# A transformer step on one core: sample attention by pairs of sequences, up projection in five groups of 424 columns

### What does this kernel compute?

```
# sample attention; keys and values lie in pages and are gathered by page_table
past = tuple(c[i][page_table].reshape((Bs, past_len) + c.shape[3:]) for c in (cache_k, cache_v, cache_kidx))
logits = einsum('btngd,btknd->btngk', qg, k_sel) * (HD_A ** -0.5) + bias
p = softmax(where(valid, logits, -inf))
o = einsum('btngk,btknd->btngd', p, v_sel)
# FFN
u = h @ W['ffn_up'][i]                        # (2048 + 64, 1024) @ (1024, 5632), float32
gate_pre, val = u[..., :D_FF], u[..., D_FF:]
gate = causal_dwconv(concat([ffn0, gate_pre]), ffn_conv_w, ffn_conv_b)
out = (gelu(gate) * val) @ W['ffn_down'][i]
```

### Which lines change?

Sample attention takes two sequences at a time: sequence x of a pair has the 64 rows from 64x on, so that its logits and its V products go to one half of the output partitions; the mask matmul, the exponential and the transposes of the weights are done once for both. K and V have four buffers each, and four sequences of both are gathered before the phase's loop starts. To make room, the scratch of the indexer lies over these buffers, and the copy of the spread matrix moves ahead. The up projection takes groups of 424 columns (the last has 416); the last gate group holds the end of the prompt and the 64 sample tokens and is copied in two parts. In the input projection the first norm waits for its gain alone.

```diff
-            sp.dma_start(gain, norm_mix.partition_broadcast(P)).then_inc(par, 16)
+            sp.dma_start(gain, norm_mix.partition_broadcast(P)).then_inc(gain_ld, 16)
...
-            dve.wait_ge(par, 48)
+            dve.wait_ge(gain_ld, 16)
             norm(0)
...
-        groups = [(g * 512, 512) for g in range(4)] + [(SEQ, TS)]
+        WIDE = 424
+        groups = [(g * WIDE, min(WIDE, NT - g * WIDE)) for g in range(5)]
...
+                        n = min(m, SEQ - at)
+                        op = act.activation(gpre[:, b, 2 + at:2 + at + n], src[:, 0:n], ACT.Copy)
+                        if n < m:
+                            op = act.activation(gprs[:, b, :, 2:W1], src[:, n:m].rearrange("p (b t) -> p b t", t=DEC_SEQ), ACT.Copy)
...
-        raw = keep("raw", [P, 2, R * D])
-        kp = keep("kp", [P, 2, R, P])
+        PAIRS = DEC_BATCH // 2
+        kraw = keep("kraw", [P, 4, R * P])
+        v = keep("v", [P, 4, R * P])
...
-                    gather_cache(pool, "cache_k", kraw, 0, k_ld)
-                    for b in range(2):
-                        pool.wait_ge(*pe_s.at(f"T{2 + b}_{GR - 1}", 0))
+                    pool.wait_ge(*pe_s.at(f"T3_{GR - 1}", 0))
+                    pool.wait_ge(*vec_s.at("sp", 0))
+                    for b in range(4):
+                        gather_cache(pool, "cache_k", kraw[:, b, :], b, k_ld[b])
+                    pool.wait_ge(*pe_s.at(f"S{len(chunks) - 1}_1", 0))
+                    for b in range(4):
                         gather_cache(pool, "cache_v", v[:, b, :], b, v_ld[b])
...
-            PG = [list(range(8 * g, 8 * g + 8)) for g in range(R // 8)] + [[R]]
+            PG = [list(range(4 * g, 4 * g + 4)) for g in range(R // 4)] + [[R]]
...
+                    for p in range(PAIRS):
...
+                            for lo, n in parts:
+                                for x in range(2):
+                                    b = 2 * p + x
+                                    keys = kTn[:, b * DEC_SEQ:(b + 1) * DEC_SEQ] if lo else kT[:, x, at:at + n]
+                                    pe.matmul(out[64 * x:64 * x + 64, lo:lo + n], Q[:, b, :, :].rearrange("p h s -> p (h s)"), keys, start=True, stop=False, skip_group_check=True)
+                                mm = pe.matmul(out[:, lo:lo + n], spread[:, 2 * p:2 * p + 2, :].rearrange("p b r -> p (b r)"), msk[:, at + lo:at + lo + n], start=False, stop=True, skip_group_check=True)
...
+                        if p + 1 < PAIRS:
+                            for b in (2 * p + 2, 2 * p + 3):
+                                turn_keys(b)
...
-                                        mm = pe.transpose(pb[4 + bank][:, x * TS:(x + 1) * TS], lg[:, r:PAST:R], ident[0:TS, 0:TS])
+                                        mm = pe.transpose(pb[4 + bank][:, x * P:(x + 1) * P], lg[:, r:PAST:R], ident)
...
-                                        mm = pe.matmul(pb[6][0:TS, 0:P], PT[:, bank, x, :], v[:, b % 2, r * P:(r + 1) * P], start=r == 0, stop=False)
+                                            mm = pe.matmul(pb[6][rows, 0:P], PT[:, bank, j, rows], v[:, b % 4, r * P:(r + 1) * P], start=r == 0, stop=False, skip_group_check=True)
...
+                        act.activation(lg[:, :], lg[:, :], ACT.Exp, bias=neg[:, :], accum_out=tot[:, :]).then_inc(*act_s.step(f"E{p}"))
```

More of the change, by code:

```diff
@@ L746, in _ @@
                         pe(f"T{n - 1}")
+                    if n == 0:
+                        dve.wait_ge(par, 32)
                     for q in range(2):
@@ L1121, in body @@
                         act.wait_ge(*pe_s.at(f"g{b}{g}", i))
[L1122 to L1127, removed]
+                        at, m = groups[g]
+                        src = ps[:, bank_of[b, "g", g], 0:m]
+                        n = min(m, SEQ - at)
+                        op = act.activation(gpre[:, b, 2 + at:2 + at + n], src[:, 0:n], ACT.Copy)
+                        if n < m:
+                            op = act.activation(gprs[:, b, :, 2:W1], src[:, n:m].rearrange("p (b t) -> p b t", t=DEC_SEQ), ACT.Copy)
+                        op.then_inc(*act_s.step(f"g{b}{g}"))
                     act.wait_ge(*vec_s.at(f"c{b}5", i))
@@ L3406, in attention_sample @@
         spread = keep("spread", [TS, DEC_BATCH, TS], BF16)
-        raw = keep("raw", [P, 2, R * D])
-        kp = keep("kp", [P, 2, R, P])
-        kraw = raw[:, :, :].rearrange("p a x -> p (a x)")
-        v = kp[:, :, :, :].rearrange("p a r d -> p a (r d)")
-        k_ld, v_ld = outer.enter_context(nc.semaphore("as_k_loaded")), [outer.enter_context(nc.semaphore(f"as_v_loaded{k}")) for k in range(2)]
+        PAIRS = DEC_BATCH // 2
+        kraw = keep("kraw", [P, 4, R * P])
+        v = keep("v", [P, 4, R * P])
+        kp = kraw[:, 0:2, :].rearrange("p a (r d) -> p a r d", d=P)
+        raw = kraw[:, 2, :].rearrange("p (a x) -> p a x", a=2)
+        k_ld, v_ld = [[outer.enter_context(nc.semaphore(f"as_{x}_loaded{k}")) for k in range(4)] for x in "kv"]
         cache_rows = lambda name: t[name].rearrange("n (q r) d -> (n q) (r d)", q=4)
@@ L3428, in attention_sample @@
             kin = sb("kin", [TS, 2, D])
-            qid = sb("qid", [TS, 4, 2, D])
+            qid = kraw[0:TS, 3, 0:512].rearrange("p (h a d) -> p h a d", h=4, a=2)
             eps = sb("eps", [TS, 1])
@@ L3432, in attention_sample @@
             kiN = sb("kiN", [P, 4, DEC_SEQ])
-            kiT = sb("kiT", [P, 4, PAST])
-            rl = sb("rl", [P, 2, 2, 512])
+            kiT = v
             wi2 = sb("wi2", [P, 4])
@@ L3439, in attention_sample @@
             tie = ctx.enter_context(nc.sbuf_tensor("ai_tie", [TS, L], BF16))
+            nth_at = nc.sbuf_base
             seen = nth = sb("nth", [TS, L])
-            spread_raw = sb("spread_raw", [TS, DEC_BATCH, TS])
+            rl = nc.alloc_sbuf_tensor_at("ai_rl", [P, 2, 2, 512], F32, offset=-(-nth_at // 32) * 32)
+            spread_raw = kraw[0:TS, 3, 512:1024].rearrange("p (b r) -> p b r", b=DEC_BATCH)
             halves = sb("halves", [TS, SEARCH_BITS + 1])
@@ L3465, in attention_sample @@
             act_s = steps_of("act", ["sq", "std", "Q", "k", "Qi"] + [f"T{p}_{g}" for p in range(4) for g in range(GR)] + [f"R{c}_{k}" for c, _ in enumerate(chunks) for k in range(2)] + [f"t{r}" for r in range(1, 32)])
-            vec_s = steps_of("vec", ["ss", "r", "nq", "nk", "ni", "gq", "gi", "qid", "wi"] + [f"A{c}" for c, _ in enumerate(chunks)]
+            vec_s = steps_of("vec", ["ss", "r", "nq", "nk", "ni", "gq", "gi", "qid", "wi", "sp"] + [f"A{c}" for c, _ in enumerate(chunks)]
                              + ["M"] + ["t0", "m0", "u0s", "u0"] + [f"{k}{r}" for r in range(1, 32) for k in ("t", "a", "m", "u") + (("v",) if r == 8 else ())]
-                             + ["fU", "f1", "fd", "fv", "fz", "fs", "fr", "f2", "fn", "eq", "nt", "ex", "no", "mk", "sp"])
+                             + ["fU", "f1", "fd", "fv", "fz", "fs", "fr", "f2", "fn", "eq", "nt", "ex", "no", "mk"])
             pool_s = steps_of("pool", [f"kp{b}" for b in range(DEC_BATCH)])
@@ L3653, in _ @@
                     op.then_inc(*vec_s.step("wi"))
+                    dve.tensor_copy(spread[:, :, :], spread_raw[:, :, :]).then_inc(*vec_s.step("sp"))
                     for c, (at, m) in enumerate(chunks):
@@ L3731, in attention_sample @@
             FAR = PAST - P
[L3732 to L3739, removed]
+            B = sb("B", [P, P + DEC_SEQ])
+            kT = sb("kT", [P, 2, PAST])
+            lg = sb("lg", [P, L])
+            PT = sb("PT", [P, 2, 4, P])
+            mxs = sb("mxs", [P, 9])
+            neg = sb("neg", [P, 1])
+            tot = sb("tot", [P, 1])
+            o_sb = sb("o", [P, 2, D])
             o_all = sb("o_all", [TS, 512])
@@ L3757, in attention_sample @@
             pv = [("P", 0)] + [x for g in range(n_pg) for x in ([("P", g + 1)] if g + 1 < n_pg else []) + [("V", g)]]
[L3759 to L3762, removed]
+            turns = lambda p, first, by: [f"T{b}_{g}" for b in (2 * p, 2 * p + 1) for g in range(first, GR, by)] if p < PAIRS else []
+            pe_s = steps_of("pe", turns(0, 0, 1) + [x for p in range(PAIRS) for x in [f"L{p}_{c}" for c in range(NC_)] + turns(p + 1, 0, 1) + [f"{k}{p}_{g}" for k, g in pv]] + ["oT"])
+            act_s = steps_of("act", turns(0, 0, 2) + [x for p in range(PAIRS) for x in [f"E{p}"] + turns(p + 1, 0, 2) + [f"e{p}_{g}" for g in range(n_pg)]] + ["oT"])
+            vec_s = steps_of("vec", turns(0, 1, 2) + [x for p in range(PAIRS) for x in [f"L{p}_{c}" for c in range(NC_)] + [f"ng{p}"] + turns(p + 1, 1, 2) + [f"rc{p}", f"o{p}"]])
             block = nc.Block()
@@ L3766, in _ @@
                 def _(sp):
[L3767 to L3771, removed]
+                    for x in range(2):
                         for h in range(NH):
-                            sp.dma_start(t["oas"][b * DEC_SEQ:(b + 1) * DEC_SEQ, h * D:(h + 1) * D], o_sb[h * DEC_SEQ:(h + 1) * DEC_SEQ, b % 2, :]).then_inc(o_st[b % 2], 16)
```

(162 more changed lines are left out.)

5 lines of the change are left out of this document (2 added, 3 removed).

### What does the profiler show before the change?

One profiled execution on the slowest core, in us unless ns is written; L12 is line 12 of the kernel. 1 busy time (PEld: TensorE's weight loads), 2 busy tenths in 40 slices (PEclk: granted clock), 3 DMA queues, 4 the chain that ended last, 5 costly groups with the idle time before them and its releaser, 6 DMA issues. The chain is left out here.

```text
span 5398.5 us, 70275 instructions
## 1 busy us (share of the span) xinstructions
PE 4423.6 (82%) x26224; PEld 3566.5 (66%) x26224; DVE 2547.6 (47%) x5267; ACT 1961.0 (36%) x3332; POOL 379.1 (7%) x579
## 2 busy tenths in 40 slices
PE   7778949999965487566561889799999999899999
PEld 7657848888854254343430557588888888688787
DVE  4889816777655456787427323322222222212232
ACT  3667623333333465778444223211111111111143
POOL 1111140000000110000110001000000000000000
PEclk9889969999977688778785879899999999999999
DMA  5342330000001210000120316511111110634221
GB/s 182 100 135 67 95 63 13 13 17 13 7 10 27 85 38 25 3 4 4 41 78 16 126 64 202 171 32 48 48 38 42 48 48 24 218 105 167 94 74 59
DMA packets 339161, 357.08 MB, mean 66 GB/s; under 512 B 147611, under 2 KB 284553, under 8 KB 332553
## 3 DMA queue, kind: packets, MB, share of 16 engines
q1 hardware_dynamic: 292537, 180.39, 12.2%
q0 software_dynamic: 46416, 173.92, 9.5%
HBM read 233.18 MB, written 122.19 MB: 66 GB/s over the span
## 5 line engine op out<-in xcount | busy, mean ns | idle before, releaser
L1094 PE MATMUL fu_ps<-fu_h_hi,fu_w_lo 128*128 128x512 f32 (+1 forms) x1760 | 653.3, 371 | 32.5 <-DVE fu_h_lo L1151 31.0
L1095 PE MATMUL fu_ps<-fu_h_lo,fu_w_hi 128*128 128x512 f32 (+1 forms) x1760 | 652.2, 371 | 0.0
L1096 PE MATMUL fu_ps<-fu_h_hi,fu_w_hi 128*128 128x512 f32 (+1 forms) x1760 | 651.0, 370 | 0.0
L1334 PE MATMUL fd_ps<-fd_w_lo,fd_a_hi 128*128 128x512 f32 (+1 forms) x1088 | 427.6, 393 | 21.7 <-DVE fd_w_lo L1465 18.2
L1335 PE MATMUL fd_ps<-fd_w_hi,fd_a_lo 128*128 128x512 f32 (+1 forms) x1088 | 425.5, 391 | 0.0
L1336 PE MATMUL fd_ps<-fd_w_hi,fd_a_hi 128*128 128x512 f32 (+1 forms) x1088 | 425.2, 391 | 0.0
L1094 PEld LDWEIGHTS fu_ps<-fu_h_hi,fu_w_lo 128*128 128x128 f32 x1760 | 336.1, 191 | 92.0 <-issue 34.0
L1096 PEld LDWEIGHTS fu_ps<-fu_h_hi,fu_w_hi 128*128 128x128 f32 x1760 | 335.6, 191 | 57.0
L1095 PEld LDWEIGHTS fu_ps<-fu_h_lo,fu_w_hi 128*128 128x128 f32 x1760 | 336.0, 191 | 56.5
L1127 ACT ACTIVATE fu_gpre<-fu_ps 128x512 f32<-128x512 f32 x88 | 52.5, 599 | 719.4 <-PE fu_ps L1096 719.3
L3014 PE MATMUL ap_ps<-ident,ap_lg 128*128 128x128 f32 x1088 | 197.9, 331 | 113.8 <-ACT ap_lg L3093 73.3
(11 more groups left out here) (595 smaller groups left out, 9342.4 us busy)
## 6 DMA issues: line engine op xcount, KB each, us to landing
fd_x<-x SPq DMA_DIRECT2D x48, 512.0 KB, 4.6
aT<-fu_gate POOLq DMA_DIRECT2D x22, 1056.0 KB, 8.0
fu_w_raw<-in_ffn_up SPq DMA_DIRECT2D x44, 512.0 KB, 5.4
fd_a<-aT SPq DMA_DIRECT2D x32, 704.0 KB, 4.8
x<-fd_x POOLq DMA_DIRECT2D x32, 512.0 KB, 3.0
fd_w_raw<-in_ffn_down SPq DMA_DIRECT2D x10, 1024.0 KB, 12.4
zT<-pi_zc POOLq DMA_DIRECT2D x44, 212.0 KB, 2.2
za<-pi_za POOLq DMA_DIRECT2D x16, 546.0 KB, 3.1
```

The costliest lines, as they stand in the source:

```text
L1094: pe.matmul(out, wl, hh, start=(k == 0), stop=False)
L1095: pe.matmul(out, wh, hl, start=False, stop=False)
L1096: mm = pe.matmul(out, wh, hh, start=False, stop=(k == KD - 1))
L1334: pe.matmul(out, a_hi[:, s, k, 0:n], w_lo[:, k, cols], start=first, stop=False)
```

### What were the times without the change?

| what | value |
|---|---|
| median of three runs | 5396.5 us (5395.92 to 5400.29) |
| profiled execution | 5400.06 us, span 5398.5 us |
| TensorE busy | 4423.6 us (82%) |
| VectorE, ScalarE busy | 2547.6 us (47%), 1961.0 us (36%) |
| sample attention, its loop over sequences | about 2937 to 3235 us of the span, granted clock 0.84 |
| up projection | about 3487 to 4589 us of the span, granted clock 0.99 in its middle |

### Did it help?

Change in run time: -3.5%.

The changed kernel takes 5209.51 us (5207.9 to 5212.47) where the kernel before takes 5398.14 us on the same chip: the ratio is 0.9649, with a 95% interval of 0.9637 to 0.966. That is 189 us less; the forecast was 156 us less, and the time lies 2.5 us under the range that was given.

The account below looks back on a forecast made before the run. TensorE was taken to bound both main stretches touched; 76 + 35 + 30 + 10 - 3 + 8 = 156 us off 5396.5 gave 5240 us, range 5212 to 5272, with chance 0.96 of being faster.

Parts of the forecast that it names:

- Up projection: Up projection: 424-column matmuls about 190 ns apart, 22.8 us a half instead of 24.47; 76 us less over 44 halves.
- Logits: Sample attention: a pair overlaps one pass and shares the mask, about 0.9 us of 2.66 a chunk, 30 us in all.
- V products and transposes of the weights: Sample attention: a pair's V products cost 7 us instead of 14, transposes halve from 64 to 32; 35 us in all.
- The exponential: Sample attention: one exponential for two sequences blocks evacuations less; 10 us, an estimate.
- Start: Kernel start: VectorE stands until 22.89 us for a constant the first norm doesn't need; about 8 us come forward.
- the three terms in the loop: Sample attention's loop: logits 30 us, V products with transposes of the weights 35 us, exponential 10 us less.
- The stores at the end: End of sample attention's loop: more small stores give back 3 us.

### Why was the prediction right in its direction and too small?

**The main cause.** The kernel became 189 us faster because TensorE, busy for 251.3 of 298 us of sample attention's loop before and for 979.6 of 980 us in the middle of the up projection, was given shorter work in both: the loop lost 106 us (306.0 to 199.6 us) and the up projection 78 us (1120.2 to 1042.5 us). About half of the loop's gain comes from pairs whose matmuls write to different halves of the output partitions and run at the same time. With the logits of a pair put back on one half alone the kernel took 5256.80 us, with the V products put back alone 5258.98 us, against 5231.02 us of the changed kernel on the same chip: 25.8 and 28.0 us are the halves' own share (25 us each between the loop's first matmul and the output projection's). The other half of the loop's gain is put down to what is done once a pair, the mask, the transposes of the weights and the stop for the exponential; that is read from the traces, and no run put it back alone.

**Up projection: right.** The prediction took the distance of 424-column matmuls as 190 ns from the input projection's rows and forecast 76 us; the traces show 77.7. With 512 and 64 columns put back alone the kernel took 5311.62 us, 80.6 us more. What was saved is the narrow group: its 64-column matmuls stood 108 ns apart (2.59 us for 24), though the difference between 512 and 424 columns (228 and 190 ns) says 0.43 ns a column, about 28 ns for 64. The Trainium skill, in "TensorE: Matmul & The Clock Gate", section "LDWEIGHTS (loading the stationary operand)", gives a weight load as its columns divided by 1.2 in ns, which makes an estimated 107 ns for 128 columns; the 108 ns between the narrow matmuls, each with a load of 128 columns, agree. No run changed the load alone, so that it sets this distance is not shown.

**Logits: the failed step.** The prediction said that of a pair's four passes only one overlaps another, so that a chunk would go from 2.66 to 1.76 us, 30 us in all. The trace shows four passes on two halves in 1.08 us, where two on one half took 1.07: both passes of one sequence overlap those of the other, a chunk takes 1.33 us, and the part fell by 45.0 us. On one half the four took 1.93 us and the chunk 2.18: of the 1.33 us that a pair's chunk lost, 0.85 came from the halves, where the prediction had put 0.43, and the rest, 0.48, from the mask, as forecast. The evidence stood in the kernel before: in prompt attention the passes onto both halves, in the same order, came at half the distance (55 against 112 ns), which one overlap in four can't give. The prediction used this ratio for V and not for the logits. The Trainium skill, in "TensorE: Matmul & The Clock Gate", section "Measured speedup vs the span model", gives small matmuls that are packed side by side on the array one matmul's duration and some 4 ns for each further one; 1.08 against 1.07 us agrees.

**V products and transposes of the weights: mechanism right, sum too small.** The prediction named 7 us for V and 32 transposes at 0.12 us saved per pair, which is 10.8 us, and wrote down 9, so 35 us in all; the traces show 47.0 us. Its own parts give 43. What lies above that is put down to TensorE's clock, which the prediction left out. The rows of the windows view show it: stretch, us; busy us and count of PE, PEld, DVE, ACT, POOL; granted clock; DMA share and GB/s. First the kernel before: a whole V part at full clock, then the wait for the exponential in another sequence, the key transposes behind it, and the first 16 V passes. Then the kernel after: key transposes of a pair, with the wait, in two stretches and the V part behind them.

```profile
3007.70:3019.70 12.00, 12.00 (x100) 10.91 (x99) 1.01 (x2) 3.27 (x6) 0.00 (x0) 1.00 0.01 1
...
2959.60:2962.80 3.20, 1.02 (x8) 0.78 (x8) 1.55 (x4) 2.59 (x1) 0.00 (x0) 1.00 0.00 0
2963.00:2976.40 13.40, 10.87 (x55) 9.35 (x56) 3.08 (x4) 6.22 (x8) 0.00 (x0) 0.50 0.00 0
...
2973.34:2976.78 3.44, 3.44 (x18) 3.27 (x17) 0.00 (x0) 0.60 (x1) 0.00 (x0) 0.53 0.00 0
```

```profile
2958.10:2972.50 14.40, 8.91 (x41) 6.74 (x40) 4.86 (x8) 8.86 (x7) 0.94 (x1) 0.64 0.07 15
2972.60:2977.40 4.80, 3.66 (x24) 2.48 (x25) 2.83 (x3) 2.65 (x3) 0.00 (x0) 1.00 0.90 379
2977.50:2991.40 13.90, 13.66 (x169) 11.08 (x167) 1.02 (x2) 5.33 (x10) 0.94 (x1) 1.00 0.41 154
```

In both kernels the granted clock falls to half, the 1.2 GHz level, in or right behind each stop of TensorE for ScalarE's exponential, as here from 1.00 (2959.60 to 2962.80 us) to 0.50 (from 2963.00 us). Before the change it was still there when V began in five of eight sequences, and sixteen V passes took 3.5 to 3.7 us instead of 1.96: 8.3 us in all. After it, the transposes of two sequences follow each wait, and the clock is back at 2.4 GHz (1.00) before V begins; only the last pair, which has no transposes there, pays, 2.3 us. The difference is 6 us; with the 43 us that is 49, 2 more than the part lost.

**The exponential: too small.** The prediction put 10 us on "one exponential for two sequences". The traces show 17.7 us less for the key transposes with the wait behind them. Before and after, two groups of keys are transposed, then TensorE waits until ScalarE is through with its exponential of 3.72 us:

```profile
2996.95 3.72 ACT L3872 ACTIVATE aa_lg<-aa_lg,aa_neg 64x4104 f32<-64x4104 f32 x1 [13.87 <-DVE aa_neg L3915]
2998.93 0.86 PEld L3805 LDWEIGHTS aa_ps<-ident,as_raw 128*128 128x128 f32 x8 [2.67 <-DMA as_raw<-in_cache_k,as_idx]
2998.93 1.09 PE L3805 MATMUL aa_ps<-ident,as_raw 128*128 128x128 f32 x8 [2.59 <-DMA as_raw<-in_cache_k,as_idx]
...
3001.72 1.97 PE L3805 MATMUL aa_ps<-ident,as_raw 128*128 128x128 f32 x8 [1.70 <-ACT aa_kT L3867]
```

```profile
2958.06 1.09 PE L3816 MATMUL aa_ps<-ident,as_kraw 128*128 128x128 f32 x8
...
2958.76 3.72 ACT L3892 ACTIVATE aa_lg<-aa_lg,aa_neg 128x4104 f32<-128x4104 f32 x1 [11.33 <-DVE aa_neg L3937]
...
2963.53 1.97 PE L3816 MATMUL aa_ps<-ident,as_kraw 128*128 128x128 f32 x8 [4.38 <-ACT aa_kT L3887]
```

The exponential of 128 rows takes as long as that of 64, and TensorE stands 4.29 us before (2.59 for K and 1.70 for ScalarE) and 4.38 after. Eight such stops, 33.2 us in all, became four of 17.8 us: 15.4 us. The other 2.3 us lie between the stops. This is read from the two traces; no run took the exponential apart.

**Gathering ahead: nothing.** The prediction gave it no time, and that was right, though the kernel before waited 15.5 us for K in all: these waits lay inside the stop for the exponential, which was 4.36 us long in a sequence whose K was there already and 4.29 us in the one above. With two sequences ahead instead of four, and each K gathered when its buffer is free, the kernel took 5229.22 us against 5231.02.

**Start: too large.** The prediction had 8 us come forward. The first projection matmul does start 8.7 us earlier (30.05 to 21.35 us), but the lead is nearly gone by the second tile. Its first matmul, and the preparation of the weights by ScalarE, first before and then after:

```profile
36.16 3.64 ACT L507 ACTIVATE pi_w_hi<-pi_w_raw 128x4096 fp32r<-128x4096 f32 x1 [2.30 <-DMA pi_w_raw<-in_w_in]
45.44 0.43 PE L436 MATMUL pi_psz<-pi_wr_lo,pi_th 128*128 128x364 f32 x1 [0.40 <-DVE pi_th L600]
```

```profile
33.79 3.62 ACT L507 ACTIVATE pi_w_hi<-pi_w_raw 128x4096 fp32r<-128x4096 f32 x1 [7.47 <-DMA pi_w_raw<-in_w_in]
43.06 0.67 PE L436 MATMUL pi_psz<-pi_wr_lo,pi_th 128*128 128x364 f32 x1 [6.24 <-DVE pi_th L600]
```

The weights land only 2.4 us earlier, ScalarE waits 7.47 us for them, and TensorE waits 6.24 us for the tile behind them, so 2.4 us are left there; the second store of results stands at 58.9 instead of 59.4 us. The 3.8 us at the phase's last store (706.9 instead of 710.7) are of the size of the scatter: on another chip six kernels with the same code up to there had the RWKV phase's first matmul at 736.0 to 739.5 us. So are the 3.8 us in prompt attention, which the change leaves alone (898.3 to 902.8 us in the same six).

**The range.** The errors of the three terms in the loop (15, 12 and 8 us) all point the same way, and 28 us below the likeliest time had no room for them; only the start (8 us put, at most 3.8 found) offset a little. The stores at the end gave back 3.4 us, where 3 had been put.

### What carries over to other kernels?

Two float32 matmuls of 64 output rows each that write to the two halves of the output partitions cost as much here as one; work out such a pair from the distance of starts in a phase that does it already, and use it for every term. Cut a token axis into equal groups: a narrow rest costs more than its columns (108 ns here for 64 columns, 190 for 424). A wait that vanishes is worth only what no other wait covers: before adding buffers, see what releases TensorE next after the transfer has landed.

### What did the runs show of the hardware that was not expected?

In the kernel the logits of a pair's two sequences are two whole matmuls, one behind the other, each with two passes to its own half; the passes are not interleaved by hand, and still four take 1.08 us on two halves and 1.93 us on one. And the key transposes of a pair behind a stop kept the slow clock away from the V products: the granted clock was back at the 2.4 GHz level by 2972.6 us, and the V products from 2977.5 us on ran at it throughout.
